# States of past chunks in a chunked scan, in place of products of B and C for each pair of chunks

**Profiler page.** How to read it: one execution, slowest core, us unless ns; L and a number is a source line. 1 busy time by engine, 2 the same in 40 slices (tenths; PEclk the granted TensorE clock), 3 DMA queues, 4 the chain that set the end, 5 groups by cost and what they waited for, 6 DMA issues and landing times.

```text
span 1141.7 us, 14666 instructions
## 1 busy us (share of the span) xinstructions
PE 1133.9 (99%) x5722; PEld 953.0 (83%) x5722; DVE 684.7 (60%) x787; ACT 525.2 (46%) x618; POOL 36.3 (3%) x93
## 2 busy tenths in 40 slices
PE   9999999999999999999999999999999999999998
PEld 8888888888888988888888888899888888888886
DVE  5778778888754755655665312497665555552124
ACT  5667676767433643443434211475434444332213
POOL 6000001010100000000000000000000000000000
PEclk9999999999999999999999999999999999999999
DMA  8244344443232233232232323512232322323221
GB/s 273 75 131 135 123 130 129 129 130 130 74 111 87 98 111 111 74 110 97 86 110 78 108 109 104 172 38 75 93 111 79 105 98 86 110 79 116 100 74 74
DMA packets 85390, 121.74 MB, mean 107 GB/s; under 512 B 4215, under 2 KB 71391, under 8 KB 85344
## 3 DMA queue, kind: packets, MB, share of 16 engines
q1 hardware_dynamic: 85162, 121.02, 31.9%
q10 hardware_dynamic: 182, 0.07, 0.0%
HBM read 118.92 MB, written 2.16 MB: 106 GB/s over the span
## 4 chain that ended last, share of the span: by engine, by line
PE 99%; DVE 0%; issue 0%; POOL 0%; DVEq 0%; ACT 0%; POOLq 0%
PE bank L1011 28%; PE bank L304 19%; PE bank L306 18%; PE bank L305 18%; PE bank L509 6%; PE bank L788 2%; PE bank L797 1%; PE bank L426 1%; PE bank L746 1%; PE bank L719 1%; PE bank L1185 1%; PE bank L1200 0%; PE bank L1201 0%; PE bank L1202 0%; PE bank L449 0%; PE bank L661 0%
## 5 line engine op out<-in xcount | busy, mean ns | idle before, releaser
L304 PE MATMUL bank<-h_hi,w_hi 128*128 128x512 f32 x928 | 363.1, 391 | 0.0
L306 PE MATMUL bank<-h_hi,w_lo 128*128 128x512 f32 x928 | 361.3, 389 | 0.0
L305 PE MATMUL bank<-h_lo,w_hi 128*128 128x512 f32 x928 | 361.1, 389 | 0.0
L274 DVE TENSOR_TENSOR w_lo<-raw,w_hi 128x2048 fp32r<-128x2048 f32 x90 | 206.2, 2291 | 217.5 <-ACT w_hi L269 217.5
L528 DVE SCALAR_TENSOR_TENSOR tmp<-bank,par,tmp 128x511 f32<-128x511 f32 (+2 forms) x248 | 184.8, 747 | 133.0 <-ACT tmp L519 120.0
L269 ACT ACTIVATE w_hi<-raw 128x2048 fp32r<-128x2048 f32 x90 | 171.5, 1906 | 152.8 <-PE bank L1011 152.3
L306 PEld LDWEIGHTS bank<-h_hi,w_lo 128*128 128x128 f32 x928 | 174.2, 188 | 36.8
L304 PEld LDWEIGHTS bank<-h_hi,w_hi 128*128 128x128 f32 x928 | 174.2, 188 | 36.5 <-issue 0.8
L305 PEld LDWEIGHTS bank<-h_lo,w_hi 128*128 128x128 f32 x928 | 174.3, 188 | 35.5
L519 ACT ACTIVATE tmp<-bank,par 128x512 f32<-128x512 f32 x112 | 86.3, 775 | 227.8 <-PE bank L306 207.6
L1011 PE MATMUL bank<-w_lo,act_hi 128*128 128x512 f32 x348 | 107.2, 389 | 0.0
(11 more groups left out here) (195 smaller groups left out, 1026.2 us busy)
## 6 DMA issues: line engine op xcount, KB each, us to landing
raw<-in_ffn_w_up SPq DMA_DIRECT2D x44, 1024.0 KB, 5.0
raw<-in_ffn_w_down SPq DMA_DIRECT2D x22, 1024.0 KB, 4.9
raw<-in_ssd_w_in SPq DMA_DIRECT2D x19, 1024.0 KB, 5.5
decay<-ac_dram SPq DMA_DIRECT2D x16, 512.0 KB, 4.4
raw<-in_ssd_w_out SPq DMA_DIRECT2D x8, 1024.0 KB, 4.9
from_start<-ac_dram SPq DMA_DIRECT2D x32, 128.0 KB, 4.0
xres<-in_x SPq DMA_DIRECT2D x4, 512.0 KB, 5.9
result<-xres SPq DMA_DIRECT2D x3, 512.0 KB, 2.6
```

Of the source, the lines that this page charges most:

```text
L274: dve.tensor_tensor(lo[:], raw[n % 2][:], hi[:].bitcast(F32), ALU.subtract).then_inc(lo_ready, 1)
L304: pe.matmul(dst, wh, xh, start=first, stop=False, **kw)
L305: pe.matmul(dst, wh, xl, start=False, stop=False, **kw)
L306: return pe.matmul(dst, wl, xh, start=False, stop=last, **kw)
```

**Starting point.**

| what | before |
|---|---|
| time, median of 3 runs | 1142.83 us (1142.41 to 1143.74) |
| the profiled execution: own time | 1143.45 us |
| the profiled execution: span | 1141.7 us |
| TensorE (PE) busy | 1133.9 us, 99% of the span |
| VectorE (DVE) busy | 684.7 us, 60% |
| ScalarE (ACT) busy | 525.2 us, 46% |
| TensorE's share of the chain that ended last | 99% |
| VectorE busy between 190 and 210 us, in the scan | 18.95 us of 20.00 |

**Task.**

```python
def ssd_chunked(xh, dt, a, bm, cm):
    ...
    a_cum = jnp.cumsum(a_dt, axis=-1)
    xdt = xf * dtc[..., None]
    decay = segsum_decay(a_cum)
    cb = jnp.einsum('bclgn,bcsgn->bcgls', cc, bc)
    y_diag = jnp.einsum('bcgls,bcgrls,bcsgrp->bclgrp', cb, decay, xdt)
    decay_to_end = jnp.exp(a_cum[..., -1:] - a_cum)
    states = jnp.einsum('bcsgn,bcgrs,bcsgrp->bcgrpn', bc, decay_to_end, xdt)
    chunk_decay = jnp.exp(a_cum[..., -1])

    def step(carry, inp):
        st, dec = inp
        return carry * dec[..., None, None] + st, carry

    h0 = jnp.zeros((b, g, r, p, n), jnp.float32)
    _, prev = lax.scan(step, h0, (jnp.moveaxis(states, 1, 0), jnp.moveaxis(chunk_decay, 1, 0)))
    prev = jnp.moveaxis(prev, 0, 1)
    y_off = jnp.einsum('bclgn,bcgrpn,bcgrl->bclgrp', cc, prev, jnp.exp(a_cum))
    return (y_diag + y_off).reshape(b, l, h, p)
```

**Modification.** The off-diagonal part goes through states. B is transposed to tokens on partitions once for each group (3 chunks); for each pair of heads three matmuls of B and the scaled x give a state for each past chunk, VectorE adds them up with the chunks' decays, and three matmuls with C replace the six of before. `cb_pe` keeps only the four products of a chunk with itself. The scaled x is made once for each past chunk. Declarations are left out of the diff: `PAST` is 3, `c_of(g)` is C of group g, `b_tok`, `xde` and `states` hold 3 chunks of 128 columns.

```diff
@@ -305,11 +308,13 @@
             pe.matmul(dst, wh, xl, start=False, stop=False, **kw)
             return pe.matmul(dst, wl, xh, start=False, stop=last, **kw)
 
-        def block_product(pe, dst, slot, j):
+        def block_product(pe, dst, slot, j, between=None):
             wh, wl, c = by_cols(w_hi[slot]), by_cols(w_lo[slot]), slice(j * P, (j + 1) * P)
             for k in range(DB):
                 mm = three_passes(pe, dst, wh[:, k, c], wl[:, k, c], h_hi[:, k, :], h_lo[:, k, :],
                                   k == 0, k == DB - 1)
+                if between is not None and k == DB // 2 - 1:
+                    between()
             return mm
 
 
...
@@ -642,13 +651,7 @@
 
         def end_factors_dve(dve):
             dve.wait_ge(dt_act, 7)
-            dve.tensor_tensor(end_dt[:, 0:4:3, :], to_end[:, 0:2, :], dt[:, 0:2, :], ALU.mult).then_inc(end_ready, 1)
-            dve.tensor_tensor(end_dt[:, 5, :], to_end[:, 2, :], dt[:, 2, :], ALU.mult).then_inc(end_ready, 1)
-            dve.wait_ge(end_ready, 1)
-            dve.tensor_tensor(end_dt[:, 1:5:3, :], end_dt[:, 0:4:3, :], chunk_decay[:, 1:3, :],
-                              ALU.mult).then_inc(end_ready, 1)
-            dve.wait_ge(end_ready, 3)
-            dve.tensor_tensor(end_dt[:, 2, :], end_dt[:, 1, :], chunk_decay[:, 2, :], ALU.mult).then_inc(end_ready, 1)
+            dve.tensor_tensor(end_dt[:], to_end[:, 0:PAST, :], dt[:, 0:PAST, :], ALU.mult).then_inc(end_ready, 1)
 
         QUARTERS = P // HEADS
 
...
@@ -710,41 +712,45 @@
                 pe.wait_ge(dt_vec, DT_STEPS)
             else:
                 pe.wait_ge(conv_silu, X0)
-                pe.wait_ge(diag_ready, 3 * g)
-                pe.wait_ge(off_ready, 3 * g)
+                pe.wait_ge(diag_ready, g)
+                pe.wait_ge(b_tok_ready, g)
             if g >= 2:
                 pe.wait_ge(grms_ready, g - 1)
             for c in range(NCH):
-                n = T - c * P
-                mm = pe.matmul(bank[:, CB_BANK[c], CB_AT[c]:CB_AT[c] + n], xbc[:, IB + g, cs(c)],
-                               xbc[:, IB + G + g, c * P:T], start=True, stop=True)
+                pe.matmul(bank[:, DIAG_BANK, cs(c)], xbc[:, IB + g, cs(c)], c_of(g)[:, cs(c)], start=True, stop=True)
+            for c in range(PAST):
+                mm = pe.transpose(bank[:, B_BANK, cs(c)], xbc[:, IB + g, cs(c)], ident[:])
             mm.then_inc(cb_mm, 1)
 
-        def off_act(act, g):
+        def b_tok_act(act, g):
             act.wait_ge(cb_mm, g + 1)
             if g >= 2:
-                act.wait_ge(yo_mm, QPG * (g - 1))
-            off = cb_off[g % 2]
-            for j, (i, b, n) in enumerate(((0, 0, 3), (3, 2, 2), (5, 3, 1))):
-                act.wait_ge(diag_ready, 3 * g + j + 1)
-                act.activation(off[:, i:i + n, :], chunked(bank[:, b, P:P + n * P]), ACT.Copy).then_inc(off_ready, 1)
+                act.wait_ge(st_mm, QPG * (g - 1))
+            act.activation(b_tok[g % 2][:, :, :], chunked(bank[:, B_BANK, 0:PAST * P]), ACT.Copy).then_inc(b_tok_ready, 1)
 
         def diag_dve(dve, g):
             dve.wait_ge(cb_mm, g + 1)
-            diag = chunked(cb_diag[g % 2][:, :])
-            dve.tensor_tensor(diag[:, 0, :], bank[:, 0, 0:P], upper[:], ALU.mult).then_inc(diag_ready, 1)
-            dve.tensor_tensor(diag[:, 1, :], bank[:, 2, 0:P], upper[:], ALU.mult).then_inc(diag_ready, 1)
-            dve.tensor_tensor(diag[:, 2:4, :], chunked(bank[:, 3, :])[:, 0:3:2, :],
-                              upper[:].unsqueeze(1).to_broadcast([P, 2, P]), ALU.mult).then_inc(diag_ready, 1)
+            dve.tensor_tensor(chunked(cb_diag[g % 2][:, :]), chunked(bank[:, DIAG_BANK, :]),
+                              upper[:].unsqueeze(1).to_broadcast([P, NCH, P]), ALU.mult).then_inc(diag_ready, 1)
 
         def x_tok_pe(pe, p):
             pe.wait_ge(conv_silu, X0 + p + 1)
             if p:
                 pe.wait_ge(xdt_ready, p)
-                pe.wait_ge(xde_ready, 3 * p)
+                pe.wait_ge(xde_ready, p)
             for c in range(NCH):
                 mm = pe.transpose(bank[:, TOK_BANK, cs(c)], xbc[:, p, cs(c)], ident[:])
             mm.then_inc(x_tok_mm, 1)
+
+        def state_pe(pe, p):
+            pe.wait_ge(xde_ready, p + 1)
+            if p % QPG == 0:
+                pe.wait_ge(b_tok_ready, p // QPG + 1)
+            if p:
+                pe.wait_ge(states_ready, p)
+            for c in range(PAST):
+                mm = pe.matmul(bank[:, ST_BANK, cs(c)], b_tok[p // QPG % 2][:, c, :], xde[:, c, :], start=True, stop=True)
+            mm.then_inc(st_mm, 1)
 
         def z_pe(pe, p):
             n = S_Z + 2 * (p // 2)
...
@@ -752,7 +758,8 @@
                 pe.wait_ge(lo_ready, n + 1)
             if p:
                 pe.wait_ge(gate_ready, p)
-            block_product(pe, bank[:, Z_BANK, :], n % 2, p % 2).then_inc(z_done, 1)
+            between = (lambda: state_pe(pe, 0)) if p == 0 else None
+            block_product(pe, bank[:, Z_BANK, :], n % 2, p % 2, between).then_inc(z_done, 1)
 
 
         def squares_added(p):
...
@@ -769,24 +776,20 @@
 
         def sums_pe(pe, g):
             pe.wait_ge(sum_ready, g + 1)
-            pe.wait_ge(off_ready, 3 * min(g + 2, G))
+            pe.wait_ge(b_tok_ready, min(g + 2, G))
             if g < G - 1:
-                pe.wait_ge(diag_ready, 3 * (g + 2))
+                pe.wait_ge(diag_ready, g + 2)
             pe.matmul(bank[:, SUM_BANK[g], :], ones[:], sum_hi[:, :], start=True, stop=False)
             pe.matmul(bank[:, SUM_BANK[g], :], ones[:], sum_lo[:, :], start=False,
                       stop=True).then_inc(sum_mm, 1)
 
         def y_pe(pe, p):
-            pe.wait_ge(xde_ready, 3 * (p + 1))
-            if p % QPG == 0:
-                pe.wait_ge(off_ready, 3 * (p // QPG + 1))
+            pe.wait_ge(states_ready, p + 1)
             if p:
                 pe.wait_ge(y_step, 3 * (p - 1) + 1)
             for c in range(1, NCH):
-                froms = [i for i, (a, b) in enumerate(OFF) if b == c]
-                for i in froms:
-                    mm = pe.matmul(bank[:, YO_BANK, cs(c)], xde[:, i, :], cb_off[p // QPG % 2][:, i, :],
-                                   start=i == froms[0], stop=i == froms[-1])
+                mm = pe.matmul(bank[:, YO_BANK, cs(c)], states[:, c - 1, :], c_of(p // QPG)[:, cs(c)], start=True,
+                               stop=True)
             mm.then_inc(yo_mm, 1)
             pe.wait_ge(xdt_ready, p + 1)
             pe.wait_ge(m_ready, p + 1)
...
@@ -815,6 +818,8 @@
                 pe.wait_ge(conv_done, CB)
                 pe.wait_ge(grms_ready, G - 1)
                 out_chunk(pe, 0, 0)
+            if k + 1 < IB:
+                state_pe(pe, k + 1)
             if k % QPG == 2 and k < IB - QPG:
                 cb_pe(pe, k // QPG + 1)
 
...
@@ -874,6 +879,8 @@
             n = S_X + 2 + k
             if k and k + 1 < IB:
                 tap_act(act, X0 + k + 1)
+            if k % QPG == QPG - 1 and k < IB - 1:
+                b_tok_act(act, k // QPG + 1)
             if k:
                 square_act(act, k - 1)
             if k % 2 == 0:
...
@@ -889,8 +896,6 @@
                 rms_act(act, k // QPG - 1)
             if k + 1 < IB:
                 decay_act(act, k + 1)
-            if k % QPG == QPG - 1 and k < IB - 1:
-                off_act(act, k // QPG + 1)
             if k == IB - 3:
                 y_hi_act(act, 0)
             if k == IB - 2:
...
@@ -922,14 +927,32 @@
                               dt[:, :, heads].unsqueeze(3).to_broadcast([P, NCH, 2, HD]),
                               ALU.mult).then_inc(xdt_ready, 1)
             if p:
+                dve.wait_ge(st_mm, p)
+            else:
+                dve.wait_ge(end_ready, 1)
+            dve.tensor_tensor(xde[:, :, :].rearrange("p c (h d) -> p c h d", d=HD), tok[:, 0:PAST],
+                              end_dt[:, :, heads].unsqueeze(3).to_broadcast([P, PAST, 2, HD]),
+                              ALU.mult).then_inc(xde_ready, 1)
+
+        def states_dve(dve, p):
+            def heads_of(ap):
+                return [ap[:, h * HD:(h + 1) * HD] for h in range(2)]
+
+            new = [heads_of(bank[:, ST_BANK, cs(c)]) for c in range(PAST)]
+            kept = [heads_of(states[:, c, :]) for c in range(PAST)]
+            dve.wait_ge(st_mm, p + 1)
+            if p:
                 dve.wait_ge(yo_mm, p)
-            else:
-                dve.wait_ge(end_ready, 4)
-            for c, i, n in ((0, 0, 3), (1, 3, 2), (2, 5, 1)):
-                dve.tensor_tensor(xde[:, i:i + n, :].rearrange("p c (h d) -> p c h d", d=HD),
-                                  tok[:, c:c + 1].to_broadcast([P, n, 2, HD]),
-                                  end_dt[:, i:i + n, heads].unsqueeze(3).to_broadcast([P, n, 2, HD]),
-                                  ALU.mult).then_inc(xde_ready, 1)
+            dve.tensor_copy(states[:, 0, :], bank[:, ST_BANK, 0:P]).then_inc(st_step, 1)
```

(35 more changed lines are left out.)

**Outcome.** About level: a run takes 0.39% more time than it did.

The changed kernel takes 1147.62 us (median of 6 runs, 1147.22 to 1148.51) against 1143.18 us before (6 runs in the same session). The ratio is 1.0039, with a 95% interval of 1.0029 to 1.0049: slower by about 4.4 us.

A forecast was written before the change was run, and what follows sets the result against it. TensorE was taken to bound the kernel; savings of 3.3 us against 1.3, 2.8 and 0.7 us of costs gave +1.5 us, put at +0.6 for VectorE's slack: 1143.4 us, range 1139.8 to 1148.

The forecast's parts named there:

- That TensorE bounds the scan: Whole kernel, scan included: TensorE is busy for 99% of the span, so only its work and waits count.
- The group products: Four group products, 9.3 us before; 4.0 us of products and 2.0 us of transposes after, saving TensorE about 3.3 us.
- The products of a step: Each step on TensorE: still six products, three for states and three with C, so about 1.5 us remains.
- The changes from 32-bit to rounded products: State products before the z block: first pass 0.31 us against 0.23, about 0.08 us in 16 steps, 1.3 us.
- the scaled x comes late in odd steps: VectorE's chain starts behind ScalarE's split; TensorE waits about 0.4 us in each of seven odd steps, 2.8 us.
- The wait of 0.7 us in the first step: First step: the state sum comes behind the mask on VectorE, an estimated 0.7 us.
- The step that failed: VectorE's later slack may take part of TensorE's waits, so the summed +1.5 us was put at +0.6 us.
- the sum: Forecast terms for the whole kernel added up: -3.3 + 1.3 + 2.8 + 0.7 = +1.5 us.
- The strongest way to slower: State sums take VectorE 1 us more a step; TensorE waits 0.5 us in 15 steps: about 1151 us; slower, 0.32.

**Why the prediction was right in its range and wrong in its middle.**

The main cause of the 4.4 us: TensorE now waits 7.9 us for VectorE in the scan, where before it waited for hardly anything (0.2 us), and that is more than the 3.4 us by which its own work falls (3.9 in the group products, 1.2 in the products of the steps, less 1.7 for changes between kinds of products). Of the 7.9 us, 1.1 are a wait for the conv taps that stayed in every run. For the other 6.8, two things make VectorE late, and runs showed both. Moving the scaled x ahead of the split of the weights on VectorE brought back 3.5 us (1147.62 to 1144.15); leaving the sums of the states out, with one copy in their place, brought back 3.2 us (1144.41); the two together 5.9 us (1141.68), below the kernel before.

The forecast was 1143.4 us, no measurable change, in a range of 1139.8 to 1148; 1147.62 us lies near its upper end, and the outcome is of the kind "slower by over 0.2%", which had been given a chance of 0.32, against 0.43 for a time within 0.2%. Point by point (a step is one pair of heads, 0 to 15; VectorE splits weights early in each even step and late in each odd one):

- That TensorE bounds the scan, so that only its work and waits put into it count, was right: the parts of its timeline add up to the measured difference.
- The group products were forecast to save 3.3 us and saved 3.9. The forecast took 9.3 us before and 6.0 after from busy times, which overlap; by starts they were 8.5 and 4.5. But 1.1 us of it came to nothing at once: TensorE was through with the first group earlier and waited for the conv taps in front of the first x block.
- The products of a step were taken as equal, at 1.5 us. They went from 1.43 to about 1.35, or 1.2 us over the scan.
- The changes from 32-bit to rounded products were forecast at 1.3 us and cost 1.7: not only the first pass behind one is longer, a whole block took 5.57 us in place of 5.44.
- That the scaled x comes late in odd steps, where VectorE's work starts behind ScalarE's split of the weights, was right in mechanism and size: 0.36 us in each of seven steps, 2.5 in all, for the forecast 0.4 and 2.8. In the step that it was worked out for, the instant was foreseen at 164.0 us and came at 164.08.
- The wait of 0.7 us in the first step did not come: the states were summed at 83.8, and the z block ended at 84.15.
- The step that failed is the last one: "as VectorE's later slack may take part of the waits", which took 0.9 us off the sum. In the steps that matter there is no slack. Steps 6, 10 and 14 were not in the sum and wait 3.0 us; the group sums in steps 8 and 12 wait 1.3. In all three even steps the split of the weights, the decay factors and, in two of them, two reciprocals stand ahead of the scaled x, and the five new operations push all of it back by 1.1 us, of which the shorter scaled x gives back half. Before, the scaled x of step 6 had 7.5 us to spare; now it is wanted one z block earlier. With one copy in place of the sums these waits fell from 4.2 to 1.1 us, so most of them were the new work's. With the sums kept and the scaled x made early, those in the three even steps went as well, but 2.4 us of waits then stood behind the transposes and 1.1 in the last step.
- The strongest way to slower was named for this (VectorE behind by 1 us a step, splits and masks late) and sized at half a microsecond in 15 steps. It came in five steps, at 0.6 to 1.6 us each, and what was late was the scaled x and the group sums, not the splits and masks. So this rival was partly true.

That the time still fell within the range is in part luck. The misses toward slower add up to 6.7 us (0.9 and 3.0 and 1.3 of the failed step, 1.1 for the conv taps, 0.4 for the changes of products), those toward faster to 2.8 (1.2, 0.7, 0.6 and 0.3).

The five new operations are dear for their width. The one on 64 columns took 276 ns, or 4.3 ns a column, that on 511 columns 744 ns, or 1.5; five of them on 384 columns in all took 1.09 us, and the one copy of the same 384 columns 0.55. So part of the cost does not shrink with the width. The Trainium skill, "VectorE: DVE Perf Modes", section on the trn2 errata, states a fixed cost for each instruction that reads from SBUF, and advises tiles of 512 elements or more; these operations read one operand from SBUF and one from PSUM, and these rows agree that narrow ones cost more for each column. That the scaled x waited behind a split which waited for ScalarE, while its own input was there, is what the Trainium skill's "TensorE: Matmul & The Clock Gate", section on the array's architectural detail, states of ScalarE and VectorE: their queues are strictly in order. The trace agrees: in an odd step of the changed kernel VectorE stood idle from 157.6 to 158.75 us for ScalarE's part of the split, and started the scaled x, whose transposes began at 157.9, at 163.53; put ahead of the split it started 0.7 us behind the start of the transposes.

With the sums of the states in place, 1144.15 us (the scaled x made early) is the best that a form of the changed kernel reached; whether an order of VectorE's work exists that keeps more of the gain was not tried. One thing stays open. With a tile that is always there read in place of the scaled x, the kernel took 1145.26 us, and with the state products moved behind the transposes of x as well 1142.11 us, 2.2 us of it by fewer waits behind those transposes. VectorE's own wait for the state products, 7.3 us in the first of the two, was gone in the second; that this is the reason was only argued.

**What to carry to other kernels.**

Where one engine is full and feeds on another, list for each new hand-over when its input is wanted and when it is ready, in the busiest step and not the mean one, and where in the other engine's program order it is made. A wait taken away on the full engine may come back at the next hand-over: taking the late input's 5.5 us of waits away gave back 2.4 to 3.5 us, until the second engine's work was cut too. Products saved on the full engine may be paid for by small operations on another, so count those by instructions and not by columns alone.

**What the runs showed of the hardware.**

Where TensorE did not wait, a block of 24 rounded passes took 5.53 to 5.59 us behind 32-bit products and 5.44 us behind another block. Moving the 32-bit state products next to the transposes, where such a change happens anyway, saved only 0.06 us a step of it: the transposes ahead of them then took 0.49 us in place of 0.41.
